# A third seven-product group in each gate and up chunk, with two of its weight sums formed by adding DMAs

## The edit

Each looped chunk gets three seven-product quads (positions 2, 4 and 6) in place of two (2 and 5), with the row blocks of positions 5 and 6 exchanged (`QUAD_KTS`). Two of the four weight-block sums of a group are formed in memory: SyncE loads the upper gate block twice into a two-block buffer, then GpSimd issues two DMAs that add the lower gate block and the upper up block to it. The upper gate block is no longer loaded into the ring piece, where VectorE puts the third sum; VectorE also makes the fourth. There are three such buffers, one for each group of a chunk. Two of them lie over `kmT_b` and `vm_b`, which are written to the output tensor in HBM for the time and read back in the down projection of layer 0. The third group's forms lie over the level masks, so that the masks are built after the chunks of layer 0, with a wait in layer 1's first recurrence group. Steps of the gate on VectorE and ScalarE sit at other pieces.

```diff
-SEVEN = (2, 5)
-SEVEN_APART = 6
+SEVEN = (2, 4, 6)
+SEVEN_APART = 4
+QUAD_KTS = (0, 2, 4, 6, 8, 12, 10, 14)
+SPREAD_STEPS = (0, 1, 5)
+LAST_SEVEN = 2 * SEVEN[-1] + 2
...
+            def lower_half_piece(w, kt, col):
...
+                sp.dma_start(raw[:, s, 1, :], w[(kt + 1) * P:(kt + 2) * P, bass.ds(col, COLS)]).then_inc(sems[f"arrived{s}"], 16)
+
+            def spread(w, kt, col, b, used):
+
+                sp.wait_ge(sems["piece_used"], t.value("piece_used", used))
+                for m in range(2):
+                    sp.dma_start(chunk_sums[b].two[:, m, :], w[kt * P:(kt + 1) * P, bass.ds(col, COLS)]).then_inc(sems[f"spread{b}"], 16)
...
+                if layer == 0:
+                    for n, tile in enumerate((kmT_b, vm_b)):
+                        sp.dma_start(aside(n), tile[:, :, :].rearrange("p a n -> p (a n)")).then_inc(sems["parked"], 16)
...
                         for n in range(CHUNK_PIECES):
-                            piece(wg, n // 2 * 2, j * (2 * COLS) + (1 + half) * COLS + n % 2 * D_FF)
+                            load = lower_half_piece if n in SEVEN_PIECES else piece
+                            load(wg, QUAD_KTS[n // 2], col + n % 2 * D_FF)
+                            if n in SPREAD_STEPS:
+                                m = SPREAD_STEPS.index(n)
+                                spread(wg, QUAD_KTS[SEVEN[m]], col, chunk_sum(half, m), n + 1 - spread_after[m])
                             chunk_turns(n)
...
+            def chunk_weight_sums(layer):
+
+                w = w_gate_up[layer, :, :]
+                with t.loop(0, CHUNKS_FF // 2, {f"spread{b}": 32 * 2 * len(SEVEN) // len(chunk_sums) for b in range(len(chunk_sums))}) as j:
+                    for half in range(2):
+                        col = j * (2 * COLS) + (1 + half) * COLS
+                        for n, q in enumerate(SEVEN):
+                            kt, b = QUAD_KTS[q], chunk_sum(half, n)
+                            pool.wait_ge(sems[f"spread{b}"], t.next(f"spread{b}", 32))
+                            pool.dma_start(chunk_sums[b].two[:, 0, :], w[(kt + 1) * P:(kt + 2) * P, bass.ds(col, COLS)],
+                                           accum_op=ALU.add).then_inc(sems[f"summed{b}"], 16)
+                            pool.dma_start(chunk_sums[b].two[:, 1, :], w[kt * P:(kt + 1) * P, bass.ds(col + D_FF, COLS)],
+                                           accum_op=ALU.add).then_inc(sems[f"summed{b}"], 16)
...
+            def third_sum(sums, b):
+
+                r = slot[0] % RAW
+                blocks = four_blocks(raw, r)
+                dve.wait_ge(sems[f"summed{b}"], t.next(f"summed{b}", 32))
+                dve.wait_ge(sems[f"arrived{r}"], t.value(f"arrived{r}", -16))
+                dve.tensor_tensor(blocks[:, 0, :], sums.two[:, 1, :], blocks[:, 1, :], ALU.add).then_inc(sems["sum_ready"], 1)
+
+            def fourth_sum(sums, used):
+
+                r = slot[0] % RAW
+                blocks = four_blocks(raw, r)
+                dve.wait_ge(sems["piece_used"], t.value("at", used))
+                dve.wait_ge(sems[f"arrived{r + 1}"], t.value(f"arrived{r + 1}", -16))
+                dve.wait_ge(sems["sum_ready"], t.next("sum_ready"))
+                dve.tensor_tensor(sums.all[:, :], blocks[:, 0, :], blocks[:, 3, :], ALU.add).then_inc(sems["sum_ready"], 1)
+                dve.wait_ge(sems["sum_ready"], t.next("sum_ready"))
...
-                def chunk(j, own, shared):
+                def chunk(j, half, own, shared):
 
                     for i in pieces(CHUNK_PIECES):
-                        if i + LEAD + 1 in SEVEN_PIECES:
-                            seven_sums(chunk_sums)
+                        if i + LEAD in SEVEN_PIECES:
+                            n = SEVEN_PIECES.index(i + LEAD)
+                            b = chunk_sum(half, n)
+                            third_sum(chunk_sums[b], b)
+                            fourth_sum(chunk_sums[b], i - (2 * SEVEN[n - 1] + 2) if n else 0)
                         if i + LEAD - 2 in SEVEN_PIECES:
-                            sums_low(chunk_sums)
+                            sums_low(chunk_sums[chunk_sum(half, SEVEN_PIECES.index(i + LEAD - 2))])
+                        if i == 3:
+                            gate_silu()
                         if i == 4:
-                            gate_silu()
-                        if i == 5:
                             times_up()
-                        if i == 12:
+                        if i == 6:
+                            turn_product()
+                        if i == LAST_SEVEN:
+                            shared_products(shared)
+                        if i == LAST_SEVEN + 1:
                             moved_block(gT, j * 4, "gT_ready")
-                        if i == 13:
-                            shared_products(shared)
                     own_products(own)
...
+            pe.wait_ge(sems["restored"], 32)
```

More of the change, by code:

```diff
@@ L227, in trunk @@
         vm_b = keep("vm_b", [TILES, COLS])
+        key_sums = [tuple(at(f"key_sums{n}{m}", [2, COLS], d, place[0] - (2 - n) * 2 * COLS * 4) for m, d in (("", F32), ("_lo", F32R)))
+                    for n in range(2)]
         tanh_ff = keep("tanh_ff", [TILES, COLS])
@@ L234, in trunk @@
         level_mask = keep("level_mask", [LEVELS, TILES, P // 2])
+        late_forms = tuple(at(f"late_forms_{n}", [3, P], F32R, place[0] - LEVELS * SEQ // 2 * 4 + m * 3 * P * 4)
+                           for m, n in enumerate(("hi", "lo")))
+        assert 2 * 3 <= LEVELS
         columns = keep("columns", [ROWS])
@@ L278, in trunk @@
         assert rest + 2 * 2 * 3 * P * 4 <= nc.sbuf_usable_end
-        chunk_sums = Sums(sums, sums_lo, sum_all, sum_all_lo, sums_hi)
+        chunk_sums = tuple(Sums(two, two_lo, sum_all, sum_all_lo, sums_hi)
+                           for two, two_lo in ((sums, sums_lo), key_sums[0], key_sums[1]))
+        chunk_forms = [tuple(f[:, g, :, :] for f in forms) for g in range(2)]
+        chunk_forms.append(tuple(f[:, :, :] for f in late_forms))
         over = arena + 2 * FT * SEQ * 4
@@ L375, in trunk @@
             + ["minus_max_ready", "angles_ready", "sines_ready", "lb_less_max", "lb_exp"]
-            + ["sum_ready", "sum_hi_ready", "sum_lo_ready", "own_free", "shared_free",
+            + ["masks_ready", "sum_ready", "spread0", "spread1", "spread2", "summed0", "summed1", "summed2", "parked", "restored", "sum_hi_ready", "sum_lo_ready", "own_free", "shared_free",
                "first_copied", "block_added", "down_form_ready", "gate_sum", "form_ready"]
@@ L505, in projection_ffn @@
                 wg = w_gate_up[layer, :, :]
+                spread_after = [2 * q + 2 - CHUNK_PIECES for q in SEVEN]
                 in_turns = {0: (0, 4), 1: (4, 7), 2: (7, 10), 3: (10, 13), 4: (13, 16),
@@ L526, in projection_ffn @@
                         moves(down_turns[p])(n)
+                        if layer == 0 and p == 0 and n == 10:
+                            for m, tile in enumerate((kmT_b, vm_b)):
+                                sp.dma_start(tile[:, :, :].rearrange("p a n -> p (a n)"), aside(m)).then_inc(sems["restored"], 16)
             wa = w_in_a[0, :, :]
@@ L582, in heads @@
                                    ALU.pow).then_inc(sems["head_rs_ready"], 1)
-            token_rs("mem_squares", mem_sum_sq, rs_mem, "mem_rs_ready")
[L586 to L596, removed]
+            def chunk_weight_sums(layer):
+                w = w_gate_up[layer, :, :]
+                with t.loop(0, CHUNKS_FF // 2, {f"spread{b}": 32 * 2 * len(SEVEN) // len(chunk_sums) for b in range(len(chunk_sums))}) as j:
+                    for half in range(2):
+                        col = j * (2 * COLS) + (1 + half) * COLS
+                        for n, q in enumerate(SEVEN):
[5 more added lines that the diff above has]
+                                           accum_op=ALU.add).then_inc(sems[f"summed{b}"], 16)
+            token_rs("mem_squares", mem_sum_sq, rs_mem, "mem_rs_ready")
             for i in range(ROT):
@@ L613, in _ @@
                 heads(2 * GROUP_A, HD_A)
+            token_rs("x_squares", sum_sq, rs, "rs_ready")
+            chunk_weight_sums(0)
+            token_rs("x_squares", sum_sq, rs, "rs_ready")
+            heads(8, P)
+            pool.memset(level_mask[:, :, :, :], 1.0).then_inc(sems["pool_chain"], 1)
+            pool.wait_ge(sems["pool_chain"], t.next("pool_chain"))
+            for n in range(1, LEVELS + 1):
+                size, blocks = 1 << n, P >> n
+                m = level_mask[:, n - 1, 0, :].rearrange("p (b o) -> p b o", o=size // 2)
+                pool.affine_select(out=m, in_=m, compare_op=ALU.is_ge, fill=0.0, base=0,
+                                   pattern=[[-size, blocks], [0, size // 2]], channel_multiplier=1).then_inc(sems["pool_chain"], 1)
+                pool.wait_ge(sems["pool_chain"], t.next("pool_chain"))
```

(67 more changed lines are left out.)

41 lines of the change are left out of this document (31 added, 10 removed).

## The program it belongs to

```python
D_MODEL, SEQ, DEPTH, D_FF = 2048, 256, 2, 5632
for i in range(DEPTH):
    ...
    x = x + jnp.concatenate([mix, mem_out], axis=-1) @ w_o[i]
    gate, up = _split(rms_norm(x, norm_ffn[i]) @ w_gate_up[i], (D_FF, D_FF))
    x = x + (jax.nn.silu(gate) * up) @ w_down[i]
```

## Baseline

| | before |
|---|---|
| measured time, median of 3 (lowest to highest) | 2149.78 us (2149.24 to 2150.08) |
| the profiled execution's own time | 2150.24 us |
| its span in the profile | 2148.5 us |
| TensorE matmul busy | 2135.4 us (99%) |
| VectorE busy | 1682.8 us (78%) |
| ScalarE busy | 1119.4 us (52%) |
| GpSimd busy | 56.6 us (3%) |
| DMA | 435.56 MB, 203 GB/s on average |
| chain that ended last | TensorE 99% |

### Profiler output for the unedited kernel

One profiled execution on the slowest core, in us unless ns is written; L12 is line 12 of the kernel. 1 busy time (PEld: TensorE's weight loads), 2 busy tenths in 40 slices (PEclk: granted clock), 3 DMA queues, 4 the chain that ended last, 5 costly groups with the idle time before them and its releaser, 6 DMA issues.

```text
span 2148.5 us, 29147 instructions
## 1 busy us (share of the span) xinstructions
PE 2135.4 (99%) x9992; PEld 1777.8 (83%) x9992; DVE 1682.8 (78%) x2139; ACT 1119.4 (52%) x1478; POOL 56.6 (3%) x99
## 2 busy tenths in 40 slices
PE   8999999999999999999999999999999999999999
PEld 7888888888888888888888888888888888888887
DVE  6657766898988898777666767667989898898775
ACT  7755654555455555454544544455554555555453
POOL 2101100000000000000000000000000000000000
PEclk9999999999999999999999999999999999999999
DMA  9765467667666766675665656577676667666664
GB/s 327 243 197 147 132 211 207 206 203 227 209 205 201 232 207 211 191 226 180 212 175 158 197 159 199 163 222 205 203 224 210 200 209 227 208 210 202 227 199 138
DMA packets 244568, 435.56 MB, mean 203 GB/s; under 512 B 23040, under 2 KB 43648, under 8 KB 244480
## 3 DMA queue, kind: packets, MB, share of 16 engines
q1 hardware_dynamic: 243392, 432.31, 65.1%
q10 hardware_dynamic: 1088, 2.10, 0.3%
HBM read 411.25 MB, written 2.10 MB: 192 GB/s over the span
## 4 chain that ended last, share of the span: by engine, by line
PE 99%; ACT 0%; DVE 0%; DMA 0%; issue 0%; DVEq 0%; SPq 0%; ACTq 0%
PE unit_bank L1886 30%; PE mix_bank L1928 24%; PE unit_bank L1928 24%; PE mix_bank L1898 7%; PE unit_bank L1898 7%; PE mix_bank L1886 4%; PE mix_bank L1979 1%; PE mix_bank L2109 1%; PE mix_bank L2044 0%; PE mix_bank L2006 0%; PE mix_bank L2053 0%; PE mix_bank L2095 0%; DVE w_lo L1104 0%; PE mix_bank L2017 0%; PE mix_bank L2028 0%; DMA source_T<-in_mem_T 0%
## 5 line engine op out<-in xcount | busy, mean ns | idle before, releaser
L644 ACT ACTIVATE w_hi<-raw 128x1024 fp32r<-128x1024 f32 x767 | 798.1, 1057 | 828.2 <-DVE sum_all L1128 166.5
L1104 DVE TENSOR_TENSOR w_lo<-raw,w_hi 128x1024 fp32r<-128x1024 f32 x767 | 923.4, 1221 | 353.0 <-ACT w_hi L644 346.8
L1886 PE MATMUL unit_bank<-w_hi,hT_hi 128*128 128x512 f32 (+1 forms) x576 | 181.2, 396 | 0.0
L1886 PE MATMUL unit_bank<-w_hi,hT_lo 128*128 128x512 f32 (+1 forms) x576 | 176.2, 387 | 0.0
L1886 PE MATMUL unit_bank<-w_lo,hT_hi 128*128 128x512 f32 (+1 forms) x576 | 175.9, 387 | 0.0
L1928 PE MATMUL unit_bank<-w_lo,hT_hi 128*128 128x512 f32 x480 | 147.9, 389 | 0.0
L1928 PE MATMUL mix_bank<-w_lo,hT_hi 128*128 128x512 f32 x480 | 147.8, 389 | 0.0
L1928 PE MATMUL mix_bank<-w_hi,hT_hi 128*128 128x512 f32 x480 | 147.8, 389 | 0.0
L1928 PE MATMUL unit_bank<-w_hi,hT_hi 128*128 128x512 f32 x480 | 147.8, 389 | 0.0
L1928 PE MATMUL unit_bank<-w_hi,hT_lo 128*128 128x512 f32 x480 | 147.8, 389 | 0.0
L1928 PE MATMUL mix_bank<-w_hi,hT_lo 128*128 128x512 f32 x480 | 147.7, 389 | 0.0
(11 more groups left out here) (427 smaller groups left out, 3602.7 us busy)
## 6 DMA issues: line engine op xcount, KB each, us to landing
raw<-in_w_gate_up SPq DMA_DIRECT2D x352, 512.0 KB, 4.4
raw<-in_w_down SPq DMA_DIRECT2D x176, 512.0 KB, 4.6
raw<-in_w_in_b SPq DMA_DIRECT2D x104, 512.0 KB, 3.7
raw<-in_w_o SPq DMA_DIRECT2D x64, 512.0 KB, 3.8
raw<-in_w_in_a SPq DMA_DIRECT2D x40, 512.0 KB, 3.7
moved<-turned SPq DMA_DIRECT2D x528, 32.0 KB, 2.5
raw<-in_w_mem_kv SPq DMA_DIRECT2D x31, 512.0 KB, 5.5
tanh_ff<-act_ff SPq DMA_DIRECT2D x112, 32.0 KB, 3.0
```

The lines of the kernel that those rows point to most:

```text
L644: act.activation(w_hi[:, s, :, :], raw[:, r, :, :], ACT.Copy).then_inc(sems["hi_ready"], 1)
L1104: dve.tensor_tensor(w_lo[:, r, :, :], raw[:, r, :, :], w_hi[:, s, :, :].bitcast(F32), ALU.subtract).then_inc(sems["lo_ready"], 1)
L1886: ins = pe.matmul(all_banks[2 * pair + tile][:, 0:cols], stationary[part][:, kt + j, tile * P:(tile + 1) * P], b[:, j, 0:cols], start=open ...
```

## Forecast, written ahead of the run

TensorE was taken to bound the chunk loop: 2149.8 us less 13.6 for fewer matmuls gives an ideal 2136.2, and a small loss at the bank handover makes 2137.5 us, range 2135 to 2151.

## Measured

The kernel now needs 3.1% more time.

The changed kernel takes 2216.53 us (median; 2215.77 to 2217.84) where the kernel before takes 2149.88 us (2149.24 to 2150.08) on the same chip: 1.0311 times as long, 95% interval 1.0293 to 1.0329. It is slower by 66.7 us; forecast was 12 us less. Times further down without an interval are those of single runs; all runs of the kernel before, on every chip used, lie between 2149.2 and 2150.9 us.

What follows compares the result with a forecast made beforehand.

Steps and rivals of the forecast that it cites:

- The gain itself: In the looped chunks, turning one more quad into a group removes 3 matmuls, 0.68 us a chunk, 13.6 us in all.
- VectorE's fit: In each looped chunk, VectorE's work grows by about 0.9 us to 38.2 of 41.5 us, which still fits.
- The strongest rival: In the chunks, added DMA traffic makes weights or sums late, TensorE waits about 1 us a chunk, about 2157 us; slower: 0.19.
- The bank handover: Behind a chunk's last group, joining takes 5.2 us of one 5.44 us quad; lost tenths would cost 1 to 4 us.
- The masks, the parked keys and the late forms: Outside the chunk loop's critical work, these were claimed to lie off the chain; no size was given.

## Afterwards

### Why the prediction was wrong

**The gain itself was sized right.** Three matmuls fewer a chunk, at 0.227 us each in 20 chunks, are 13.6 us. The changed kernel has exactly 60 matmuls fewer. With two gate steps of VectorE shortened, the first looped chunk of each layer, which no earlier one holds up, took 41.5 us where the one before took 42.2: the full 0.68 us. In the changed kernel itself it took 41.9 us, with a pause of 0.3 us before its second group.

**The step that failed was VectorE's fit.** It was said that VectorE's 38.2 us a chunk still fit into 41.5. The sum was right (37.9 us measured), but a sum over a chunk says nothing of where in it the work stands. From the end of a chunk's third group to the start of the next chunk's second group TensorE has 26.5 us of matmuls. VectorE has 26.1 us of work there (ten low parts, joining the shared banks and the own banks, the turned block's low part, the gate, and the sums of the first group and half of those of the second). It starts behind a first high part of ScalarE's that takes 1.1 us, and waits 2.4 us more in between, mostly for ScalarE. So the stretch takes 29.6 us, and TensorE stands still twice in it: 1.11 us before the first group and 1.96 us before the second, in every chunk but the first of a layer. Behind the second group VectorE then idles 3.5 us of 15.3. Before the change the last group ended four pieces ahead of the chunk's end in place of two, and the next chunk's second group started two pieces later: that stretch had 37.4 us of matmuls for 34.3 us of VectorE's work, and TensorE never paused.

**This is the main cause of the 67 us, shown from both sides.** Against a full gain of 13.6 us the changed kernel is 78.7 us too long: the pauses, with 0.2 us lost behind them, are 60 us of it in 18 chunks. With the added loads and adding DMAs left out, and all else in place, the chunk stayed at 44.8 us, and the kernel took 2206.4 us. With all traffic kept and two gate steps of VectorE shortened by some 2 us, the pause before the second group went and the kernel took 2170.8 us; with ScalarE's tanh moved behind the next high part too, 2159.9 us. These two hold 57 of the 67 us. They take work out; that its place counts, and not only its sum, is shown by the kernel with all of its work in which the tanh came one piece later and VectorE's last gate steps stood behind the second group's low parts: in layer 0 both pauses were gone in every chunk but one (though other waits made that kernel slower, below). In the changed kernel the pauses bring a second price: behind the second one the granted clock falls in six of the 18 chunks, to 0.65 in one stretch of 3 us, and about eight matmuls start 0.43 us apart in place of 0.227, 1.6 us each time, 10 us in all. That is the lower of TensorE's two levels, 1.2 GHz. The Trainium skill, "TensorE: Matmul & The Clock Gate", section "Wait — 56ns, not 53.3ns?", has 426.7 ns between starts for 512 columns on a cold array; the trace agrees.

**The strongest rival had the size right and the effect wrong.** The time on the slow side was laid to DMA engines near saturation: 270 GB/s at a share of 0.88, and a wait of 1 us a chunk. In the kernel with the shortened gate steps a chunk had 269 GB/s at 0.88. In the changed kernel the packets' times added up to 1.07 of what 16 engines have in the 20 us behind a third group, and the 512 KB pieces of the gate and up weights took a median of 6.5 us to land where they took 4.4. But they landed while VectorE was still behind, so that with the traffic gone the same two pauses stood there, at the same length. Only with the gate steps shortened and the tanh later does the traffic show clearly: the pause before the first group is up to 1.4 us with it and under 0.1 us without, 6 us for the kernel. The Trainium skill, "DMA: Bandwidth & Descriptors", section "Issuing engines are not separate DMA queues", says that DMAs of all issuing engines interleave on the same 16 engines; the longer landing of SyncE's pieces beside the added traffic agrees (3.9 us with it left out).

**The bank handover.** The shared banks' joining was to end 0.2 us before TensorE wants them (its terms, 2.4 and 2.73 us of 5.44, give 0.3). In the changed kernel it ended at 459.56 us, and the next chunk's matmuls started at 459.83 us without a wait:

```profile
458.87 0.69 DVE L1693 TENSOR_TENSOR act_ff<-unit_bank,up_ff 128x512 f32<-128x512 f32 x1
```

The step was right and cost nothing there, so the few microseconds that the forecast laid to it did not come. It did matter when the gate's last steps on VectorE, the transposes among them, were put at step 8: SyncE's queue then held the weight loads behind the moves of the transposed block, TensorE waited up to 3.1 us a chunk for the joined banks, and the kernel took 2278.4 us.

**Forgotten: the start of the down projection.** In the last looped chunk the block of `gT` is made at step 15 where it was made at 12, and the down projection starts with a wait for it, 2.16 us and then 1.6 us at the lower clock, in each layer: 7.5 us. The masks, the parked keys and the late forms, which were put off the chain, have no share that shows: all that is not named here is under 1 us.

What stays open: whether an order of the full work exists in which all pauses go. Three others were run: the tanh one piece later (2202.7 us), VectorE's gate steps back at those of the kernel before (2204.6 us), and the tanh later with VectorE's last gate steps at step 8 (2278.4 us). None did it.

### What to carry to other kernels

An engine whose work is 91% of a period (here 37.9 of 41.5 us) doesn't fit unless it fits in each stretch between two events of the critical engine; take its list from one deadline to the next and add it up there, first waits included. Here the extra group brought those deadlines closer together, from 37.4 to 26.5 us of matmuls, while the joining and the gate between them stayed. The Trainium skill, "Perfetto Trace Analysis", section "Identifying the Most-Contended Engine", calls the engine with the highest occupancy, the share of time in which it executes, the most contended one, TensorE apart, which it judges by other measures; here the occupancy of VectorE over the chunk fell from 88% to 85% (37.24 of 42.20 us to 37.88 of 44.82) and it still set the time, which only the stretch showed.

### What the runs showed of the hardware

The packets of GpSimd's adding DMAs took longer per byte than those of SyncE's plain loads. Over the chunks of layer 0 (372 to 800 us), queue, kind: packets, MB, share of 16 engines:

```profile
q1 hardware_dynamic: 52331, 91.00, 63.1%
q0 software_dynamic: 8119, 14.76, 18.8%
```

The 56 adding DMAs are all of q0: 18.8% for 14.76 MB, 1.27% a MB, where plain loads took 0.69% a MB, so 1.8 times the time a byte. These are times of packets, which overlap (the share reached 1.07 in one stretch), so this isn't yet a loss of bandwidth. All adding DMAs were issued by GpSimd and all plain loads by SyncE, so no run tells whether the adding or the queue makes the difference.
